# Latent attention in fewer key tiles, its queries' row tiles regrouped, and one transpose moved

**Profile.** How to read it: one execution, slowest core, us unless ns; L and a number is a source line. 1 busy time by engine, 2 the same in 40 slices (tenths; PEclk the granted TensorE clock), 3 DMA queues, 4 the chain that set the end, 5 groups by cost and what they waited for, 6 DMA issues and landing times.

```text
span 1518.1 us, 32667 instructions
## 1 busy us (share of the span) xinstructions
PE 1510.1 (99%) x13880; PEld 1174.1 (77%) x13882; DVE 637.6 (42%) x1509; ACT 475.0 (31%) x1243; POOL 1027.0 (68%) x565
## 2 busy tenths in 40 slices
PE   9999999999999999999999999999999999999998
PEld 7666888898666866669889966669888889888885
DVE  4332385445332333315844533325454535464532
ACT  3221163413221132204541232213443313343322
POOL 6976667667767677775586677773858565648653
PEclk9999999999999999999999999999999999999999
DMA  9665554455655565555545465664455554546551
GB/s 390 224 212 200 183 189 173 167 179 217 210 200 198 192 237 207 194 202 196 175 167 186 176 236 194 204 211 156 161 198 193 183 195 155 177 150 239 170 192 56
DMA packets 42625, 293.96 MB, mean 194 GB/s; under 512 B 4720, under 2 KB 5232, under 8 KB 8688
## 3 DMA queue, kind: packets, MB, share of 16 engines
q1 hardware_dynamic: 41760, 290.83, 54.5%
q10 hardware_dynamic: 720, 1.04, 0.2%
HBM read 290.81 MB, written 1.05 MB: 192 GB/s over the span
## 4 chain that ended last, share of the span: by engine, by line
PE 97%; DVE 2%; ACT 1%; issue 0%; DVEq 0%
PE ps L774 26%; PE ps L656 15%; PE ps L657 15%; PE ps L658 15%; PE ps L775 13%; PE ps L675 1%; PE ps L677 1%; PE ps L676 1%; PE ps L869 1%; PE ps L889 1%; ACT ps L1308 1%; PE ps L823 0%; PE ps L734 0%; PE ps L824 0%; PE ps L825 0%; PE ps L851 0%
## 5 line engine op out<-in xcount | busy, mean ns | idle before, releaser
L626 POOL TENSOR_TENSOR w_low<-ring 128x1024 f16<-128x1024 f32 (+1 forms) x544 | 1008.2, 1880 | 379.0 <-DMA ring<-in_w 378.7
L656 PE MATMUL ps<-hP,ring 128*128 128x256 f16 (+1 forms) x1936 | 469.1, 257 | 0.8 <-DVE work L1957 0.4
L657 PE MATMUL ps<-hP,ring 128*128 128x256 f16 (+1 forms) x1936 | 468.9, 257 | 0.0
L658 PE MATMUL ps<-hP,w_low 128*128 128x256 f16 (+1 forms) x1936 | 468.8, 257 | 0.0
L774 PE MATMUL ps<-hP,ring 128*128 128x512 f16 x1280 | 416.3, 380 | 0.0
L775 PE MATMUL ps<-hP,w_low 128*128 128x256 f16 x1280 | 349.2, 273 | 0.0
L774 PEld LDWEIGHTS ps<-hP,ring 128*128 128x128 bf16 x1280 | 125.0, 98 | 151.5 <-issue 0.4
L656 PEld LDWEIGHTS ps<-hP,ring 128*128 128x128 bf16 x1936 | 189.9, 98 | 23.3 <-issue 5.4
L657 PEld LDWEIGHTS ps<-hP,ring 128*128 128x128 bf16 x1936 | 189.2, 98 | 15.6
L658 PEld LDWEIGHTS ps<-hP,w_low 128*128 128x128 f16 x1936 | 189.2, 98 | 15.5
L774 PE MATMUL ps<-work,ring 128*128 128x512 f16 x528 | 171.8, 380 | 0.0
(11 more groups left out here) (277 smaller groups left out, 1740.8 us busy)
## 6 DMA issues: line engine op xcount, KB each, us to landing
ring<-in_w SPq DMA_DIRECT2D x261, 1024.0 KB, 4.8
ring<-in_w SPq DMA_DIRECT2D x12, 512.0 KB, 3.6
con<-in_const SPq DMA_DIRECT2D x1, 2812.0 KB, 18.3
gm<-in_gm SPq DMA_DIRECT2D x2, 1024.0 KB, 17.8
ring<-in_w SPq DMA_DIRECT2D x2, 768.0 KB, 4.9
ring<-in_w SPq DMA_DIRECT2D x2, 560.0 KB, 5.4
ring<-in_w SPq DMA_DIRECT2D x2, 544.0 KB, 3.5
xT<-in_x SPq DMA_DIRECT2D x3, 256.0 KB, 4.1
```

Of the source, the lines that this page charges most:

```text
L626: nc.gpsimd.tensor_tensor(w_low[:, c % SLOTS, a:b], ring[:, c % SLOTS, a:b], w_high[:, c % SLOTS, a:b], ALU.subtract).then_inc(split.by((c ...
L656: nc.tensor.matmul(bank, w_high[:, slot, a:a + m], rhs(k, 0), start=(k == 0), stop=False)
L657: nc.tensor.matmul(bank, w_high[:, slot, a:a + m], rhs(k, 1), start=False, stop=False)
L658: mm = nc.tensor.matmul(bank, w_low[:, slot, a:a + m], rhs(k, 0), start=False, stop=(k == kt - 1))
```

**Starting point.**

| what | value |
|---|---|
| median of 3 runs | 1520.39 us (1520.13 to 1520.46) |
| profiled run, its own time | 1520.18 us |
| its span | 1518.1 us |
| PE busy | 1510.1 us (99%) |
| DVE busy | 637.6 us (42%) |
| ACT busy | 475.0 us (31%) |
| POOL busy | 1027.0 us (68%) |
| PE's share of the chain that ended last | 97% |

**Reference program.**

```python
def mla_attention(cq, ckv, kpe, q_norm_g, w_uq, kv_norm_g, w_ukv):
    B, S, _ = cq.shape
    pos = jnp.arange(S)
    q = (rmsnorm(cq, q_norm_g) @ w_uq).reshape(B, S, N_HEADS_2, MLA_NOPE_DIM + MLA_ROPE_DIM)
    q = jnp.concatenate([q[..., :MLA_NOPE_DIM], rope(q[..., MLA_NOPE_DIM:], pos)], axis=-1)
    kv = (rmsnorm(ckv, kv_norm_g) @ w_ukv).reshape(B, S, N_HEADS_2, MLA_NOPE_DIM + MLA_V_DIM)
    k_nope, v = kv[..., :MLA_NOPE_DIM], kv[..., MLA_NOPE_DIM:]
    k_pe = rope(kpe[:, :, None, :], pos)
    k = jnp.concatenate([k_nope, jnp.broadcast_to(k_pe, (B, S, N_HEADS_2, MLA_ROPE_DIM))], axis=-1)
    return blocked_causal_softmax(q, k, v, (MLA_NOPE_DIM + MLA_ROPE_DIM) ** -0.5)
```

**Patch.**

- Two heads' keys are computed by one tile of 128 columns instead of two of 64. ScalarE copies the upper 64 rows to the free half of the bank, in the lower partitions, and VectorE scales both from there.
- The queries' 128-row products are issued for all four heads, then the 64-row products of all four.
- The query latent ("cq") goes to bank 4, one of the unit's banks, and the scores of unit "a" wait until it was taken.
- The first hidden tile of the compressed keys ("hid", 0) is issued before the third unit's ("w") turn instead of after it, and ScalarE takes it before it copies that turn.
- The list of tiles is two shorter, so later tiles stand in other banks.

```diff
--- before.py
+++ after.py
@@ -156,19 +156,19 @@
                                      ("va", 4), ("ga", 8), ("gb", 8)) for n in range(m)]
 TILES_B = [("aq", 0), ("aq", 1), ("ak", 0), ("ak", 1), ("cq", 0), ("ckv", 0), ("rk", 0), ("av", 0), ("lat", 0), ("av", 1),
            ("qc", 0), ("qc", 1), ("kc", 0), ("cvg", 0), ("cvg", 1), ("rkv", 0), ("ag", 0), ("ag", 1), ("cmp", 0), ("cg", 0),
-           ("cg", 1), ("bg", 0), ("bg", 1), ("dq", 0), ("dq", 1), ("dk", 0), ("bk", 0), ("bk", 1), ("bk", 2), ("bk", 3),
+           ("cg", 1), ("bg", 0), ("bg", 1), ("dq", 0), ("dq", 1), ("dk", 0), ("bk", 0), ("bk", 1),
            ("bv", 0), ("bv", 1), ("bq", 0), ("bq", 1), ("bq", 2), ("bq", 3), ("dk", 1), ("dv", 0), ("dv", 1), ("dg", 0),
            ("hid", 0), ("hid", 1), ("dg", 1), ("kcmp", 0), ("vcmp", 0)]
 ROPED_A = [("qi", n) for n in range(4)] + [("ki", 0)] + [("q", n) for n in range(4)] + [("k", n) for n in range(4)]
 ROT = {"q": 0, "k": 4, "qi": 8, "ki": 12}
 ROPED_B = [("rk", 0)] + [("bq", h) for h in range(4)]
-BY_DVE_B = ROPED_B + [("cq", 0), ("ckv", 0)] + [("bk", h) for h in range(4)] + [("cmp", 0), ("vcmp", 0)]
+BY_DVE_B = ROPED_B + [("cq", 0), ("ckv", 0)] + [("bk", h) for h in range(2)] + [("cmp", 0), ("vcmp", 0)]
 QK_B = [("aq", 0), ("aq", 1), ("ak", 0), ("ak", 1), ("qc", 0), ("qc", 1), ("kc", 0), ("dq", 0), ("dq", 1), ("dk", 0), ("dk", 1)]
 BY_DVE_B += QK_B + [("kcmp", 0)]
 BY_DVE_B += [(kind, n) for kind in ("ag", "cg", "bg", "dg") for n in range(2)]
 BANK_A = {t: i if i < 7 else (i + 1) % 4 for i, t in enumerate(TILES_A)}
-BANK_B = {t: i % 4 for i, t in enumerate(TILES_B)}
-PAIR_B = {8 * br + n: 2 * ((n + 1) % 2) if br < 3 else 4 + 2 * (n % 2) for br in range(4) for n in range(8)}
+BANK_B = {t: 4 if t == ("cq", 0) else i % 4 for i, t in enumerate(TILES_B)}
+PAIR_B = {8 * br + n: 2 * (n % 2) if br < 3 else 4 + 2 * (n % 2) for br in range(4) for n in range(8)}
 VALUES = [(s, "v", "v") for s in MIX_A] + [(s, kind, piece) for s in MIX_B for kind, piece in (("av", "av"), ("cvg", "cvg"), ("bv", "mla"))]
 GATES_B = [(kind, n) for kind in ("ag", "cg", "bg", "dg") for n in range(2)]
 ACT_TAKES = {
@@ -530,6 +530,7 @@
         stick_exponent = signal("stick_exponent", MIX_B)
         stick_probs = signal("stick_probs", MIX_B)
         stick_mixed = signal("stick_mixed", MIX_B)
+        moved = signal("moved", [(s, n) for s in MIX_B for n in range(2)])
         merge_tanh = signal("merge_tanh", [(s, br, n) for s in MIX_B for br in range(4) for n in range(DK)])
         merged = signal("merged", [(s, br, n) for s in MIX_B for br in range(3) for n in range(DK)])
 
@@ -988,8 +989,8 @@
                     def gemm(kind, n):
                         t = (kind, n)
                         i, b = TILES_B.index(t), BANK_B[t]
-                        if i >= 4:
-                            pe.wait_ge(*taken(s, TILES_B[i - 4]))
+                        if i > 4:
+                            pe.wait_ge(*taken(s, TILES_B[i - 4 if i != 8 else 0]))
                         end = (s, kind, n)
                         if kind in ("av", "dv", "cvg"):
                             w = 140 if kind == "cvg" else BW
@@ -1012,7 +1013,7 @@
                             mm.then_inc(done.by(end), 1)
                         elif kind == "bk":
                             pe.wait_ge(*taken(s, ("ckv", 0)))
-                            parts(ps[0:HD, b, 0:T], (s, "mla", 0), 0, 1024 + n * HD, HD, lambda part: ckvP[:, 0, part, :],
+                            parts(ps[:, b, 0:T], (s, "mla", 0), 0, 1024 + n * P, P, lambda part: ckvP[:, 0, part, :],
                                   True, True).then_inc(done.by(end), 1)
                         elif kind == "bv":
                             c, a = PLACE[s, "mla", 0][0]
@@ -1023,11 +1024,6 @@
                             nc.tensor.matmul(ps[:, b, 0:BW], at_rest(0), w_low[:, slot, a:a + BW], start=False, stop=False)
                             nc.tensor.matmul(ps[:, b, 0:BW], at_rest(1), w_high[:, slot, a:a + BW], start=False, stop=True
                                              ).then_inc(done.by(end), 1)
-                        elif kind == "bq":
-                            pe.wait_ge(*taken(s, ("rk", 0)))
-                            parts(ps[:, b, 0:T], (s, "mla", 0), 0, P * n, P, lambda part: cqP[:, 0, part, :], True, False)
-                            parts(ps[:, b, 0:T], (s, "mla", 0), 0, 512 + P * n, P, lambda part: cqP[0:HD, 1, part, :], False, True,
-                                  slice(0, HD)).then_inc(done.by(end), 1)
                         elif kind == "hid":
                             pe.wait_ge(*blk_low.at(s))
                             for k in range(16):
@@ -1044,6 +1040,16 @@
                                              start=True, stop=True).then_inc(done.by(end), 1)
                         else:
                             tile(ps[:, b, 0:T], end, DK, h_part)
+
+                    def queries():
+
+                        pe.wait_ge(*taken(s, ("rk", 0)))
+                        for n in range(4):
+                            pe.wait_ge(*taken(s, TILES_B[TILES_B.index(("bq", n)) - 4]))
+                            parts(ps[:, BANK_B["bq", n], 0:T], (s, "mla", 0), 0, P * n, P, lambda part: cqP[:, 0, part, :], True, False)
+                        for n in range(4):
+                            parts(ps[:, BANK_B["bq", n], 0:T], (s, "mla", 0), 0, 512 + P * n, P, lambda part: cqP[0:HD, 1, part, :],
+                                  False, True, slice(0, HD)).then_inc(done.by((s, "bq", n)), 1)
 
                     def half(v, h):
                         return v[HD * (h % 2):HD * (h % 2) + HD]
@@ -1080,6 +1086,7 @@
                         mm.then_inc(spread_n.by("N1"), 1)
                     gemm("cq", 0), gemm("ckv", 0), gemm("rk", 0), gemm("av", 0), gemm("lat", 0), gemm("av", 1)
                     pe.wait_ge(*taken(s, ("ak", 1)))
+                    pe.wait_ge(*taken(s, ("cq", 0)))
                     if s == "B0":
                         pe.wait_ge(*x_normed.at(DK - 1))
                     by_queries(lambda h: head(a_qkP, 0, h), lambda h: head(a_qkP, 2, h)).then_inc(scores_ready.by((s, "a")), 1)
@@ -1098,17 +1105,15 @@
                     turn(s, "s")
                     gemm("dq", 1), gemm("dk", 0)
                     mix(s, "s", "cvg", lambda t, h: c_vg_h[:, t, 0:HD], lambda t, h: c_vg_l[:, t, 0:HD])
-                    for n in range(4):
-                        gemm("bk", n)
-                    gemm("bv", 0), gemm("bv", 1)
-                    for n in range(4):
-                        gemm("bq", n)
+                    gemm("bk", 0), gemm("bk", 1), gemm("bv", 0), gemm("bv", 1)
+                    queries()
                     pe.wait_ge(*mixed_taken.at((s, "s")))
                     by_queries(lambda h: head(c_qkP, 0, h), lambda h: half(c_qkP[:, 3 - h % 2, :, :], h)
                                ).then_inc(scores_ready.by((s, "w")), 1)
                     gemm("dk", 1), gemm("dv", 0), gemm("dv", 1), gemm("dg", 0)
+                    gemm("hid", 0)
                     turn(s, "w")
-                    gemm("hid", 0), gemm("hid", 1), gemm("dg", 1)
+                    gemm("hid", 1), gemm("dg", 1)
                     mix(s, "w", "cvg", lambda t, h: c_vg_h[:, t, HD:P], lambda t, h: c_vg_l[:, t, HD:P])
                     gemm("kcmp", 0), gemm("vcmp", 0)
                     merge(0, 0)
@@ -1504,14 +1509,19 @@
                     copy_turned(s, "s")
                     take("dq", 1)
                     take("dk", 0)
+                    for n in range(2):
+                        b = BANK_B["bk", n]
+                        act.wait_ge(*done.at((s, "bk", n)))
+                        nc.scalar.activation(ps[0:HD, b, T:2 * T], ps[HD:P, b, 0:T], ACT.Copy).then_inc(moved.by((s, n)), 1)
                     take("bv", 0), take("bv", 1)
                     for n in range(4):
                         swap("bq", n)
                     exps(s, "w")
                     take("dk", 1), take("dv", 0), take("dv", 1)
                     gate("dg", 0)
+                    take("hid", 0)
                     copy_turned(s, "w")
-                    take("hid", 0), take("hid", 1)
+                    take("hid", 1)
                     gate("dg", 1)
                     take("kcmp", 0)
                     merge(0, 0), merge(0, 1)
@@ -2046,12 +2056,13 @@
                     low("dk", 0)
                     dve.wait_ge(*mixed.at((s, "s")))
                     nc.vector.tensor_copy(y_sum, ps[:, 4:6, 0:T]).then_inc(mixed_taken.by((s, "s")), 1)
-                    for h in range(4):
-                        b = BANK_B["bk", h]
-                        dve.wait_ge(*taken(s, ("rkv", 0)))
-                        dve.wait_ge(*done.at((s, "bk", h)))
-                        nc.vector.tensor_tensor(b_kT[0:HD, h, :], ps[0:HD, b, 0:T], kv_scale[0:HD, :], ALU.mult
-                                                ).then_inc(taken_dve.by((s, "bk", h)), 1)
```

(7 more changed lines are left out.)

**Forecast.** The second mixers were taken as bound by TensorE's instruction stream. A net loss of 1.2 us in each of two, minus 0.5 at B1's start, was given as about +1.8: 1522.1 us, 8 times in 10 between 1519.0 and 1523.6.

**After the run.** New time over old: 1.0023, so close to no change.

The changed kernel took 1523.65 us, the median of 15 runs (1522.36 to 1525.53), against 1520.33 us for the kernel before (15 runs, 1520.08 to 1520.52): a ratio of 1.0023 with a 95% interval from 1.0016 to 1.003, so slower by 3.3 us. The profiled run of the changed kernel took 1525.53 us, the slowest of the 15, with a span of 1523.4 us. What matters first in it is that TensorE's matmuls (PE) now wait, which they hardly did before. These are TensorE's waits over the whole span: the line that waited, the engine and line that it waited for, us in total, how often, and the longest.

A forecast was written before the change was run, and what follows sets the result against it.

The forecast's parts named there:

- the chain of waits: In each second mixer, the third unit's turn waits for swapped queries, rotations, shifts, exponentials and normalisation, from the first query's last matmul.
- the delay of the chain: In each second mixer, the first query's last matmul comes at 1113.4 instead of 1112.56, about 0.9 us later.
- The saving on TensorE: Per second mixer, six key matmuls and six weight-shape changes fewer: about 1.2 us, lost ahead of the late third unit's turn.
- The wait for the first of the buffers that held the keys: Long query tiles wait for buffers; VectorE frees the first key bank only after its copy and two products of 0.35 us.
- The first hidden tile of the compressed keys, moved ahead of the turn: It needs the second stick key's bank, whose low half VectorE writes after the normalisation in 0.41 us: 1128.4 with the delay.
- Hidden tile (1.2 us) and turn (1.4 us) then end near 1131.1: On TensorE both were over at about 1129.8 before, half a hidden pair remaining; each second mixer loses about 1.2 us net.
- 2 x 1.2 minus 0.5: Whole kernel: net loss of both second mixers less the gain at B1's start, given as about +1.8 us.
- The gain at the start of B1: The first latent's own bank ends a 0.60 us weight-load wait in B1, worth about 0.5 us once.

**Why the prediction was wrong in its size.**

The forecast was a small loss, 1522.1 us with at most 1523.6 in its range; measured were 1523.65. The direction and the chain of waits held. The size did not: a fall of TensorE's granted clock was not in the forecast, and the delay of the chain was put too low.

The main cause of the loss is the order of the queries of latent attention. With the 128-row products of all four heads ahead of the first 64-row product, the first query is finished later, and with it everything that the third unit's turn, the transposing of its probabilities on TensorE, waits for on ScalarE and VectorE. With that order alone put back, head by head, the kernel took 1519.88 us instead of 1523.65, about the 1520.19 us of the kernel before in the same series.

- The saving on TensorE, fewer key matmuls and fewer changes of weight shape, was told rightly. The keys took 0.67 us (1110.09 to 1110.76) instead of 1.41 (1109.80 to 1111.21), a change of weight shape among it, and a change between 128 and 64 rows costs 0.20 from start to start (1113.45 to 1113.65) where 0.11 is usual. The Trainium skill, "TensorEngine Tiling (Array Packing)", section "Key Properties", says that changing the tiling mode drains TensorE; the extra 0.09 us agrees with it. Nothing of this saving reached the end, as forecast, because TensorE arrived earlier at a chain that it has to wait for.
- The delay of the chain that starts at the first query's last matmul was forecast as about 0.9 us; it was 1.16 (the low half of the second stick key, a key tile of the stick-breaking branch that VectorE writes right after the third unit's normalisation, begins at 1128.46 instead of 1127.13, less the 0.17 by which the whole profile is later). The same 1.16 stand at the chain's start: that matmul came at 1113.89, or 1113.72 with the 0.17 taken off, where 1113.4 was forecast and 1112.56 is the time before. The wait for the first of the buffers that held the keys was counted. What was too small was the rest: the second head waited for the second of them, 0.40 us between starts instead of 0.11.
- The first hidden tile of the compressed keys, moved ahead of the turn, waits for the second stick key and not only for the normalisation, as forecast. That part is worth 0.71 us: with the order of the queries as changed, the kernel took 1521.89 us with the hidden tile behind the turn and 1522.6 ahead of it, with twelve matmuls in the gap so that the clock stayed up. With the queries head by head the same move made 1519.26 into 1519.88.
- The step that failed is "Hidden tile (1.2 us) and turn (1.4 us) then end near 1131.1": it took the turn's length, 1.4 us from its start to the next matmul's, over from the kernel before. In the profile of the changed kernel that distance was 2.60 us (1130.17 to 1132.77), and the turn itself lasted 2.80 us instead of 1.53 in both mixers, because the granted clock had gone to 0.50, half of 2.4 GHz. With twelve full-width matmuls in the gap ahead of the hidden tile the turn took 1.51 us and the kernel 1522.6, so the clock is about 1.05 us of the median. The two long turns together make more than that; the profiled run is the slowest of the 15, and that the median run holds one of them fits the times but was not seen. Without the fall the forecast would have been 0.5 us too low, about twice the 0.26 us by which the delay was undersized, once for each mixer.
- The forecast's sum, 2 x 1.2 minus 0.5, is 1.9 us and not the 1.8 that it gives; the 0.1 changes nothing here.
- The gain at the start of B1, where the query latent no longer waits for its bank, was forecast as 0.5 us. With only the keys' two tiles and the banks changed, TensorE's matmuls stand as in the kernel before up to 1285.77; then the first latent begins at 1285.83 instead of 1286.42, 0.59 us earlier. That kernel took 1519.26 us against 1520.19 us of the kernel before on the same chip; the interval of the ratio includes 1, so the gain is shown in the traces, one of each kernel, and fits the times without being shown by them.

**What to carry to other kernels.**

On a busy engine, first look for what starts the chain that the same engine waits for later, here the first of four queries, and keep it early; saving a few tenths by regrouping issues is worth nothing if the first result of the group comes a microsecond later. Work that is moved in front of a wait, to fill it, should itself depend on nothing that comes after what is waited for. And a wait on TensorE may cost more than its length: look at the granted clock of the stretch behind it, and at whether the spread of the runs has grown.

**What the runs showed of the hardware.**

In the changed kernel's profile TensorE's granted clock went from 1.00 to 0.50 after the engine had stood still for 1.32 us ahead of the hidden tile, and near the end of the 1.2 us of matmuls of 15 columns that followed; the turn that came next took 2.80 us. The clock stayed at 1.00 where the standstill was 0.45 us with the same narrow matmuls behind it (queries head by head, turn 1.51 us), where it was 0.98 us with the turn's transposes right behind it (hidden tile behind the turn, turn 1.53 us), and where twelve full-width matmuls filled the gap ahead of the narrow ones (turn 1.51 us). The levels seen over whole windows, 0.50 and 1.00, agree with the Trainium skill, "TensorE: Matmul & The Clock Gate", section "What's actually happening", which knows 1.2 and 2.4 GHz as its two states. The changed kernel's runs reach from 1522.36 us, as low as the lowest with the gap filled, to 1525.53, in three groups (3 runs up to 1522.66, 8 from 1523.44 to 1523.91, 4 from 1524.86). That some executions keep the clock in one or both mixers would explain it, but only the slowest was seen stretch by stretch.
